# Expert weights in one transfer of 16 KB rows each, and weight columns read with a stride of four words

## The chip, the core and the metric

One core of a Trainium2 chip runs the kernel. The metric is the device time of one execution in microseconds (us). The kernel is a Bass program in which each engine's instruction stream and its semaphores are written out by hand: TensorE (PE; its weight loads are shown as PEld), VectorE (DVE), ScalarE (ACT), GpSimd (POOL) and SyncE (SP), which issues nearly all transfers.

## The reference

The reference is one step of a two-layer backbone on 512 latent tokens (`x_sample`) and 128 context tokens (`x_prompt`), width 1024. Each layer is a mixer (an mLSTM beside grouped attention in the first, latent attention beside a gated recurrence in the second) followed by a mixture of 16 experts, each of which picks its own tokens: 64 latent and 16 context tokens, so 80 rows.

```python
def ec_moe(x, router_w, w_gate, w_up, w_down):
    bsz, n_tok, _ = x.shape
    cap = n_tok * EC_CAPACITY // N_EXPERTS
    aff = jax.nn.softmax(jnp.einsum('btd,de->bte', x, router_w).astype(jnp.float32), axis=-1)
    gate, idx = lax.top_k(jnp.swapaxes(aff, 1, 2), cap)
    bidx = jnp.arange(bsz)[:, None, None]
    xe = x[bidx, idx]
    hid = jax.nn.silu(jnp.einsum('becd,edf->becf', xe, w_gate)) * jnp.einsum('becd,edf->becf', xe, w_up)
    ye = jnp.einsum('becf,efd->becd', hid, w_down) * gate[..., None].astype(x.dtype)
    return jnp.zeros_like(x).at[bidx, idx].add(ye)
```

The gate and up matrices of an expert are 1024 x 512 words, the down matrix is 512 x 1024. Each is 2 MB (2048 KB) in fp32, so the 48 of a layer are some 101 MB. The sum over an expert's 512 hidden columns does not depend on the order in which they are held.

## The kernel before

The program runs in stages: a front stage (modulation vectors, first projection), the first mixer, its attention, an output projection with the routing, the experts, then the same for the second layer and a last norm. The change touches the expert stages, one a layer, built by `experts` inside `out_and_route`.

**Weights.** `EXPERT_ORDER` lists the 48 matrices of a layer in the order in which they are wanted: gate and up of experts 0 and 1, then down of expert 0, gate and up of expert 2, down of 1, and so on. They share eleven SBUF buffers of 128 partitions x 4096 words (`wraw`); `SLOT_OF` says which, `FREED_BY` whose product must be over before a buffer is loaded again. A matrix comes in four transfers (`PARTS`) of 512 KB (`load_piece`, L1402 to L1410; `load_weights`, L1412 to L1414):

- gate and up: partition p gets rows 8p to 8p + 7 of the matrix, 16 KB that lie in a row in HBM; a piece is two of these rows, 4 KB per partition.
- down: piece f gets rows 128f to 128f + 127, one row of 4 KB per partition.

SP issues the first four matrices (`AT_ONCE`) before the output projection (L1638), the next four piece by piece as that projection frees its buffers (L1656), three more between the steps of the routing (`sync_after`), and the other 37 in a loop that waits for `FREED_BY` (L1937 to L1939). Each buffer has a semaphore; `landed(m)` (L1416) is the count at which matrix m is complete, and TensorE waits for that count ahead of the first product with it (L2046, L2072).

**An expert.** GpSimd gathers the expert's 80 rows from `xm_rows` (L1954). TensorE turns them into columns, eight transposes whose operand has a stride of eight words (L1981); ScalarE (L2102) and VectorE (L2176) scale them into `xgT`. `into_hidden(e, h)`, called for h = 0 and 1, multiplies with gate and up: for four k, both matrices, four blocks f of hidden columns and two halves c of a block, a weight load of 64 columns and a matmul of 80 columns (L2053). In fp32 each stands in the trace twice, so a half is 128 weight loads and 128 matmuls. `turn(e + 1)`, the transposes of the next expert, stands between the two halves. ScalarE applies silu (L2129, once an expert), VectorE multiplies into `hidT` (L2202), TensorE multiplies with the down matrix of the expert before (`down`: L1993 for latent and L1999 for context rows, 32 records each), VectorE weighs the result (L2216, L2221) and GpSimd adds it to `x_rows` with a scattered transfer (L1959). VectorE's next L2216 waits until that transfer has landed. TensorE's order is `into_hidden(e, 0)`, `turn(e + 1)`, `into_hidden(e, 1)`, `down(e - 1)`.

Expert 0 runs another way: the weights are the moving operand (`first_hidden`), and its hidden rows are turned by four transposes (`turn_first_hidden`, L2058 to L2062).

```python
for f in range(FB):
    for c in range(0, P, WT):
        at = k * 512 + f * P + c
        mm = pe.matmul(psum[c:c + WT, b, f * CAP:(f + 1) * CAP], wraw[SLOT_OF[m]][:, at:at + WT], rows,
                       start=(k == 0 and f == 0), stop=(k == KD - 1), skip_group_check=True)
```

Of the kernel before, what the change touches and what calls it, by code (L numbers as in the profile page):

```python
# [22 lines left out]
P = 128  # L23
# [28 lines left out]
CAP = CAPS + CAPP  # L52
FB = FF // P
# [41 lines left out]
def build(nc, A, O):  # L95
    ctx = ExitStack()
    with ctx:
        place = {}

        def sb(name, shape, dt=F32):  # L100
            t = ctx.enter_context(nc.sbuf_tensor(name, shape, dt))
            place[name] = nc.sbuf_base - 4 * math.prod(shape[1:])
            return t
# [29 lines left out]
        ident = sb("ident", [P, P])  # L133
        small = sb("small", [P, 640])
        hold = sb("hold", [P, 2, D])
        psum = ctx.enter_context(nc.psum_tensor("psum", [P, 8, 512], F32))

        def bank(n, w=512):
            return psum[:, n, 0:w]
# [1242 lines left out]
        EXPERT_W = ("exp_w_gate", "exp_w_up", "exp_w_down")  # L1382
        EXPERT_ORDER = [(0, 0), (1, 0)]
# [11 lines left out]
        AT_ONCE = 4  # L1395
        LAST_SLOTS = (2, 3, 7, 8)
        wraw = [nc.alloc_sbuf_tensor_at(f"wraw{i}", [P, 4096], F32, offset=place[n] + 4 * at) for i, (n, at) in enumerate(SLOT_AT)]
        PARTS = 4
        SLOT_OF = [m % NSLOT for m in range(3 * NE - 4)] + list(LAST_SLOTS)
        FREED_BY = [max([x for x in range(m) if SLOT_OF[x] == SLOT_OF[m]], default=None) for m in range(3 * NE)]  # L1400

        def load_piece(sp, l, m, i, ready):  # L1402

            n, e = EXPERT_ORDER[m]
            w = 4096 // PARTS
            if n == 2:
                piece = A[EXPERT_W[n]][l, e].rearrange("(f p) n -> f p n", p=P)[i]
            else:
                piece = A[EXPERT_W[n]][l, e].rearrange("(p k) n -> p (k n)", p=P)[:, i * w:(i + 1) * w]
            sp.dma_start(wraw[SLOT_OF[m]][:, i * w:(i + 1) * w], piece).then_inc(ready[SLOT_OF[m]], 16)  # L1410

        def load_weights(sp, l, m, ready):  # L1412
            for i in range(PARTS):
                load_piece(sp, l, m, i, ready)  # L1414

        def landed(m):  # L1416

            return 16 * PARTS * SLOT_OF[:m + 1].count(SLOT_OF[m])

        def expert_semaphores(l):  # L1420
            return [sem(f"x{l}_w{i}") for i in range(NSLOT)]
# [6 lines left out]
        def out_and_route(l, early, ready, following, x_in, final_w=None):  # L1428
# [102 lines left out]
            def sync_after(sp, selected):  # L1531
                sp.wait_ge(s["lg"], TILES)
                sp.wait_ge(s["st"], 16 * ST)
                load_weights(sp, l, AT_ONCE + 4, ready)
                sp.wait_ge(selected, 1)
                load_weights(sp, l, AT_ONCE + 5, ready)
                sp.wait_ge(s["row0"], 16 * 2)
                sp.wait_ge(s["row1"], 16 * 2)
                sp.wait_ge(s["rowp"], 16)
                load_weights(sp, l, AT_ONCE + 6, ready)  # L1540
# [82 lines left out]
            with nc.Block(f"out_{l}") as block:  # L1623
                @block.sync
                def _(sp):
# [24 lines left out]
                    for k in range(KD):  # L1650
                        if k < KD - 1:
                            sp.wait_ge(s["chunk"], k + 1)
                        else:
                            sp.wait_ge(s["mm"], 2 * TILES)
                        for m in range(2):
                            load_piece(sp, l, AT_ONCE + 2 * (k // PARTS) + m, k % PARTS, ready)  # L1656
                    then["sync"](sp)

                @block.tensor
                def _(pe):  # L1660
# [21 lines left out]

                    PROMPT_STEPS = [(k, h) for k in range(PARTS) for h in range(2)] + [(k, h) for h in range(2) for k in range(PARTS, KD)]

# [212 lines left out]
        def experts(l, ready, routed, following, x_in, final_w=None):  # L1897
# [9 lines left out]
            hid, sg = cs(FF), cs(FF + 256)  # L1907
# [3 lines left out]
            WT = 64  # L1911
# [11 lines left out]
            def hidden_banks(e):  # L1923
                return (5, 3) if e % 2 else (2, 6)

            def down_banks(e):
                return (4, 7) if e < NE - 1 else (2, 6)
# [49 lines left out]
            def tensor(pe):  # L1977
# [25 lines left out]
                def first_hidden():  # L2003
# [5 lines left out]
                    for m in (0, 1):  # L2009
                        pe.wait_ge(ready[m], landed(m))  # L2010
# [27 lines left out]
                def into_hidden(e, h):  # L2038
                    both = (PLACE_OF[0, e], PLACE_OF[1, e])
                    if h == 0:  # L2040
                        pe.wait_ge(s["xca"], e + 2)
                        pe.wait_ge(s["xcd"], e + 2)
                        if e >= 2:
                            pe.wait_ge(s["hid"], e - 1)
                        for m in both:
                            pe.wait_ge(ready[SLOT_OF[m]], landed(m))  # L2046
                    for k in range(4 * h, 4 * h + 4):
                        rows = xgT[:, e % 2, k, :]
                        for m, b in zip(both, hidden_banks(e)):
                            for f in range(FB):  # L2050
                                for c in range(0, P, WT):
                                    at = k * 512 + f * P + c
                                    mm = pe.matmul(psum[c:c + WT, b, f * CAP:(f + 1) * CAP], wraw[SLOT_OF[m]][:, at:at + WT], rows,  # L2053
                                                   start=(k == 0 and f == 0), stop=(k == KD - 1), skip_group_check=True)
                    if h:
                        mm.then_inc(s["mm"], 2)

                def turn_first_hidden():  # L2058
                    pe.wait_ge(s["hid"], 1)
                    for f in range(FB):  # L2060
                        mm = pe.transpose(bank(6)[:, f * CAP:(f + 1) * CAP], hid[0:CAP, f * P:(f + 1) * P], ident[0:CAP, 0:CAP])
                    mm.then_inc(s["hT"], 1)  # L2062

                def down(e):
                    m = PLACE_OF[2, e]
                    if e:
                        pe.wait_ge(s["hid"], e + 1)
                    else:
                        pe.wait_ge(s["hs"], 4)
                    if 0 < e < NE - 1:  # L2070
                        pe.wait_ge(s["ys"], e)
                    pe.wait_ge(ready[SLOT_OF[m]], landed(m))  # L2072
                    b, bp = down_banks(e)
                    for f in range(FB):
                        pair = [wraw[SLOT_OF[m]][:, f * D + c * 512:f * D + (c + 1) * 512] for c in range(2)]
                        samples(b, hidT[e % 2][:, f, :], pair, f == 0, f == FB - 1)
                        mm = prompts(bp, hidT[e % 2][:, f, :], pair, f == 0, f == FB - 1)
                    mm.then_inc(s["mm"], 1)
# [3 lines left out]
                for e in range(1, NE):  # L2082
                    into_hidden(e, 0)
                    if e == 1:
                        turn_first_hidden()
                    elif e < NE - 1:
                        turn(e + 1)
                    into_hidden(e, 1)
                    if e == 1:
                        turn(2)  # L2090
                    down(e - 1)
# [964 lines left out]
        ready = expert_semaphores(0)  # L3056
# [10 lines left out]
        ready = expert_semaphores(1)  # L3067
# [57 lines left out]
```

## Time and profile before

| | |
|---|---|
| median of 3 runs | 1393.1 us (1390.18 to 1395.51) |
| profiled execution | 1392.07 us |
| its span, first to last instruction | 1390.3 us |
| mean granted TensorE clock | 0.981 |
| TensorE busy | 1289.3 us, 93% |
| VectorE, ScalarE, GpSimd busy | 665.8, 491.9, 280.4 us |
| weight loads busy (beside the matmuls) | 955.2 us |
| DMA | 334.27 MB in 105827 packets |

A busy time is the union of an engine's records; records of TensorE overlap, since column halves work side by side and matmuls are pipelined. "Idle before" is the engine's idle time ahead of a group, and what stands behind the arrow is what released it; "issue" means that the profile shows nothing that it waited for. A DMA share of 1 means that all 16 DMA engines had packets under way.

### The profile page before, as it was taken

To read this page: it belongs to the slowest core of one execution; us is meant where nothing else is said; L and a number is where in the kernel's file an instruction comes from. 1 tells how busy PE (TensorE), PEld (TensorE's weight loads), DVE (VectorE), ACT (ScalarE), POOL (GpSimd) and SP (SyncE) were. 2 spreads that over 40 slices of the span, in tenths; PEclk is the share of its full clock that TensorE was granted. 3 is DMA by queue.
4 is the path that set the end of the run, shared out by engine and by line. 5 is a ranking of instruction groups with operands and counts; after the bars stand their busy time and mean duration, and the time that the engine had idled before them with its cause. 6 is when DMAs were issued, how large, how long until landed. Compare 5 with 4: busy or idle time off the path is not lost. (4 is left out here: it accounts for less than half of the span.)

```text
span 1390.3 us, 34498 instructions
## 1 busy us (share of the span) xinstructions
PE 1289.3 (93%) x14873; PEld 955.2 (69%) x14873; DVE 665.8 (48%) x1574; ACT 491.9 (35%) x1131; POOL 280.4 (20%) x239
## 2 busy tenths in 40 slices
PE   5999998879899999999989999989999999999996
PEld 1755566756687577777768999555578576777773
DVE  1535614677635243333345646956654433333336
ACT  2723213766423211111125468665533321111113
POOL 0000103596101011111110030645400201111101
PEclk7999999999999999999998999999999999999997
DMA  9688861041448999999982012050065999999985
GB/s 362 233 318 336 334 225 47 5 167 46 157 195 320 365 368 377 375 375 368 369 314 57 1 65 70 1 227 1 1 245 197 391 344 374 376 373 378 376 299 182
DMA packets 105827, 334.27 MB, mean 240 GB/s; under 512 B 23182, under 2 KB 29164, under 8 KB 99532
## 3 DMA queue, kind: packets, MB, share of 16 engines
q1 hardware_dynamic: 99276, 310.11, 59.0%
q0 software_dynamic: 5824, 19.86, 6.1%
q8 instruction: 117, 1.92, 0.6%
q10 hardware_dynamic: 576, 2.10, 0.4%
q14 instruction: 34, 0.28, 0.1%
HBM read 308.13 MB, written 23.89 MB: 239 GB/s over the span
## 5 line engine op out<-in xcount | busy, mean ns | idle before, releaser
L2053 PE MATMUL psum<-proj,wraw 128*64 128x80 f32 x7680 | 285.6, 234 | 14.8 <-issue 14.5
L2053 PEld LDWEIGHTS psum<-proj,wraw 128*64 128x64 f32 x7680 | 272.7, 137 | 32.1 <-issue 29.7
L2102 ACT ACTIVATE proj<-psum,proj 128x64 f32<-128x64 f32 x232 | 67.3, 395 | 289.8 <-PE psum L1981 289.8
L1993 PE MATMUL psum<-wraw,proj 128*32 128x512 f32 x1152 | 156.0, 596 | 2.2 <-ACT proj L2108 1.2
L1959 POOL DMA_INDIRECT x_rows<-modrow,idx x30 | 42.8, 1428 | 430.6 <-DVE modrow L2221 430.6
L2216 DVE SCALAR_TENSOR_TENSOR modrow<-psum,proj 64x512 f32<-64x512 f32 x60 | 44.9, 749 | 132.0 <-PE psum L1999 131.6
L1336 POOL TENSOR_SCALAR ring<-ring,small 128x640 f32<-128x640 f32 x48 | 90.2, 1883 | 40.3 <-DVE small L1275 39.9
L1999 PE MATMUL psum<-wraw,proj 128*16 128x256 f32 x1152 | 96.4, 379 | 1.4 <-issue 0.9
L2176 DVE TENSOR_SCALAR proj<-psum,proj 128x64 f32<-128x64 f32 x232 | 55.7, 317 | 85.4 <-PE psum L1981 85.4
L1999 PEld LDWEIGHTS psum<-wraw,proj 128*16 128x16 f32 x1152 | 35.5, 97 | 80.5 <-issue 73.6
L1266 DVE TENSOR_REDUCE small<-psum 128x1 f32<-128x640 f32 (+1 forms) x80 | 57.3, 716 | 53.8 <-PE psum L1241 53.4
L421 PE MATMUL psum<-ring_rounded,xT_rounded 128*128 128x512 f32 (+1 forms) x200 | 76.6, 383 | 3.2 <-DVE xr_rounded L638 3.2
L423 PE MATMUL psum<-ring_rounded,xr_rounded 128*128 128x512 f32 (+1 forms) x200 | 74.0, 370 | 0.0
L422 PE MATMUL psum<-ring_rounded,xT_rounded 128*128 128x512 f32 (+1 forms) x200 | 73.9, 370 | 0.0
L1665 PE MATMUL psum<-ring_rounded,proj_rounded 128*128 128x512 f32 x160 | 65.4, 409 | 1.8 <-DVE xT_rounded L1793 1.5
L2202 DVE TENSOR_TENSOR proj<-proj,psum 128x320 f32<-128x320 f32 x30 | 14.6, 488 | 108.2 <-ACT proj L2129 108.2
L1667 PE MATMUL psum<-ring_rounded,xT_rounded 128*128 128x512 f32 x160 | 63.5, 397 | 0.0
L1666 PE MATMUL psum<-ring_rounded,proj_rounded 128*128 128x512 f32 x160 | 62.8, 392 | 0.0
L1993 PEld LDWEIGHTS psum<-wraw,proj 128*32 128x32 f32 x1152 | 38.1, 110 | 35.7 <-issue 12.9
L1310 ACT ACTIVATE ring<-psum,small 128x640 f32<-128x640 f32 x64 | 50.8, 794 | 25.0 <-DVE small L1269 21.0
L2221 DVE SCALAR_TENSOR_TENSOR modrow<-psum,proj 16x256 f32<-16x256 f32 x120 | 57.7, 481 | 1.8
L1210 PE MATMUL psum<-ident,ring 128*128 128x128 f32 x320 | 46.9, 278 | 9.7 <-POOL ring L1336 7.0
(524 smaller groups left out, 2366.3 us busy)
## 6 DMA issues: line engine op xcount, KB each, us to landing
wraw<-in_exp_w_gate_dram SPq DMA_DIRECT2D x128, 512.0 KB
wraw<-in_exp_w_up_dram SPq DMA_DIRECT2D x128, 512.0 KB
wraw<-in_exp_w_down_dram SPq DMA_DIRECT2D x128, 512.0 KB
ring<-in_ada_w_dram SPq DMA_DIRECT2D x29, 1024.0 KB, 7.1
hold<-in_ada_w_dram SPq DMA_DIRECT2D x14, 1024.0 KB, 6.7
ring<-in_ev_w_in_dram SPq DMA_DIRECT2D x4, 2048.0 KB, 12.5
xr<-x_rows SPq DMA_DIRECT2D x15, 512.0 KB, 6.6
proj<-in_ada_w_dram SPq DMA_DIRECT2D x5, 1024.0 KB, 8.3
```

The source lines that it names most:

```text
L421: pe.matmul(bank(n % UB, w), xTh[:, k, tok], mv[:, k, :], start=(k == 0), stop=False)
L422: pe.matmul(bank(n % UB, w), xTh[:, k, tok], mv_low[:, k, :], start=False, stop=False)
L423: mm = pe.matmul(bank(n % UB, w), xTl[:, t, k, :], mv[:, k, :], start=False, stop=(k == KD - 1))
L1336: pool.tensor_scalar(Pb[u % NB][:, 0:w], Pb[u % NB][:, 0:w], rr[:, u % NB:u % NB + 1], None, ALU.mult).then_inc(s["n"], 1)
L1665: pe.matmul(bank(u % 4), xh[:, t % 2, k, :], wv_high[:, k, cut], start=first, stop=False)
L1666: pe.matmul(bank(u % 4), xh[:, t % 2, k, :], wv_low[:, k, cut], start=False, stop=False)
L1667: return pe.matmul(bank(u % 4), x_low, wv_high[:, k, cut], start=False, stop=last)
L1993: mm = pe.matmul(psum[quad(q, 32), b, :], xs[:, quad(q % 2, 32)], pair[q // 2], start=first, stop=last)
L1999: mm = pe.matmul(psum[quad(q, CAPP), b, 0:QP], xs[:, CAPS:CAP], pair[q // 2][:, q % 2 * QP:(q % 2 + 1) * QP], start=first, stop=last)
L2053: mm = pe.matmul(psum[c:c + WT, b, f * CAP:(f + 1) * CAP], wraw[SLOT_OF[m]][:, at:at + WT], rows, start=(k == 0 and f == 0), stop=(k == KD ...
L2102: ins = act.activation(xgT[:, e % 2, k, lo:hi], bank(0)[:, k * CAP + lo:k * CAP + hi], ACT.Identity, scale=scale_of[:, c, k:k + 1], bias=s ...
L2221: return dve.scalar_tensor_tensor(out=y[CAPS:CAP, q * QP:(q + 1) * QP], in0=psum[rows, down_banks(e)[1], 0:QP], scalar=gd[rows, 1, e:e + 1 ...
```

## The change

```diff
+        IN_PIECES = range(AT_ONCE, AT_ONCE + 4)
...
             n, e = EXPERT_ORDER[m]
             w = 4096 // PARTS
-            if n == 2:
-                piece = A[EXPERT_W[n]][l, e].rearrange("(f p) n -> f p n", p=P)[i]
-            else:
-                piece = A[EXPERT_W[n]][l, e].rearrange("(p k) n -> p (k n)", p=P)[:, i * w:(i + 1) * w]
+            piece = A[EXPERT_W[n]][l, e].rearrange("(p k) n -> p (k n)", p=P)[:, i * w:(i + 1) * w]
             sp.dma_start(wraw[SLOT_OF[m]][:, i * w:(i + 1) * w], piece).then_inc(ready[SLOT_OF[m]], 16)

         def load_weights(sp, l, m, ready):
-            for i in range(PARTS):
-                load_piece(sp, l, m, i, ready)
+
+            n, e = EXPERT_ORDER[m]
+            sp.dma_start(wraw[SLOT_OF[m]][:, :], A[EXPERT_W[n]][l, e].rearrange("(p k) n -> p (k n)", p=P)).then_inc(ready[SLOT_OF[m]], 16)

         def landed(m):

-            return 16 * PARTS * SLOT_OF[:m + 1].count(SLOT_OF[m])
+            return sum(16 * (PARTS if i in IN_PIECES else 1) for i in range(m + 1) if SLOT_OF[i] == SLOT_OF[m])
...
                                 for c in range(0, P, WT):
-                                    at = k * 512 + f * P + c
-                                    mm = pe.matmul(psum[c:c + WT, b, f * CAP:(f + 1) * CAP], wraw[SLOT_OF[m]][:, at:at + WT], rows,
+                                    at = k * 512 + c * FB + f
+                                    mm = pe.matmul(psum[c:c + WT, b, f * CAP:(f + 1) * CAP], wraw[SLOT_OF[m]][:, at:at + (WT - 1) * FB + 1:FB], rows,
                                                    start=(k == 0 and f == 0), stop=(k == KD - 1), skip_group_check=True)
...
-                        mm = pe.transpose(bank(6)[:, f * CAP:(f + 1) * CAP], hid[0:CAP, f * P:(f + 1) * P], ident[0:CAP, 0:CAP])
+                        mm = pe.transpose(bank(6)[:, f * CAP:(f + 1) * CAP], hid[0:CAP, f::FB], ident[0:CAP, 0:CAP])
```

A matrix comes in one transfer, 16 KB in a row per partition; the four that the output projection's buffers hold back (m = 4 to 7, `IN_PIECES`) still come in four pieces each. The down matrix is laid out like the others: partition p holds its rows 4p to 4p + 3. For its product block f of the hidden columns must be the columns 4p + f, so gate and up weights are read from every fourth word, and the four transposes of expert 0 read their operand so too.

On SP, where the routing meets the expert stage of the first layer, these rows stood before (names are destination<-source, then the shape and how often; `wraw` numbers tell the buffers apart):

```order
L1410 DMA wraw_64<-in_exp_w_up_dram 128x1024
L1410 DMA wraw_65<-in_exp_w_down_dram 128x1024
L1410 DMA wraw_66<-in_exp_w_gate_dram 128x1024 x4
L1410 DMA wraw_67<-in_exp_w_up_dram 128x1024 x4
L1410 DMA wraw_68<-in_exp_w_down_dram 128x1024 x4
L1932 DMA proj<-mod_rows 64x512 x2
```

and these stand there now:

```order
L1408 DMA wraw_64<-in_exp_w_up_dram 128x1024
L1408 DMA wraw_65<-in_exp_w_down_dram 128x1024
L1413 DMA wraw_66<-in_exp_w_gate_dram 128x4096
L1413 DMA wraw_67<-in_exp_w_up_dram 128x4096
L1413 DMA wraw_68<-in_exp_w_down_dram 128x4096
L1931 DMA proj<-mod_rows 64x512 x2
```

The pieces stay as they were; twelve transfers of 1024 words per partition have become three of 4096, ahead of the same small loads. No transfer has changed its place.

## Rows read from the trace of the kernel before

**Rows 1.** The page: span and the transfer queues (packets, MB, share of 16 engines).

```profile
span 1390.3 us, 34498 instructions
...
DMA packets 105827, 334.27 MB, mean 240 GB/s; under 512 B 23182, under 2 KB 29164, under 8 KB 99532
...
q8 instruction: 117, 1.92, 0.6%
```

**Rows 2.** Windows: engines' busy us (instructions), PEclk, DMA share, GB/s.

```profile
15.00:20.00 5.00, 3.56 (x16) 0.22 (x16) 0.00 (x0) 0.00 (x0) 0.00 (x0) 0.57 1.01 428
380.00:390.00 10.00, 10.00 (x49) 8.17 (x48) 4.78 (x13) 4.68 (x7) 0.00 (x0) 1.00 1.02 401
550.00:600.00 50.00, 49.00 (x1005) 36.44 (x997) 17.46 (x45) 8.25 (x27) 7.02 (x6) 1.00 1.03 374
1355.00:1360.00 5.00, 5.00 (x77) 2.31 (x76) 0.49 (x1) 0.44 (x1) 0.00 (x0) 1.00 0.03 7
```

**Rows 3.** Timeline of TensorE: start us, length us, records, [idle before <-releaser].

```profile
584.50 4.65 PE L2053 MATMUL psum<-proj,wraw 128*64 128x80 f32 x128
589.08 1.11 PE L1981 MATMUL psum<-ident,proj 80*128 80x80 f32 x8
...
600.00 3.81 PE L2053 MATMUL psum<-proj,wraw 128*64 128x80 f32 x102
604.48 1.18 PE L2053 MATMUL psum<-proj,wraw 128*64 128x80 f32 x26 [0.67 <-issue]
...
606.64 3.47 PE L2053 MATMUL psum<-proj,wraw 128*64 128x80 f32 x93
611.15 1.46 PE L2053 MATMUL psum<-proj,wraw 128*64 128x80 f32 x35 [1.04 <-issue]
```

**Rows 4.** Waits of TensorE: total us, times, longest us.

```profile
PE psum L2053 <- issue: 14.5, 19, 2.0
```

**Rows 5.** Timeline of ScalarE, both expert stages, line L2129 alone.

```profile
497.22 0.44 ACT L2129 ACTIVATE proj<-psum 128x320 f32<-128x320 f32 x1 [2.64 <-PE psum L2053]
...
708.57 0.44 ACT L2129 ACTIVATE proj<-psum 128x320 f32<-128x320 f32 x1 [14.31 <-PE psum L2053]
...
1142.66 0.44 ACT L2129 ACTIVATE proj<-psum 128x320 f32<-128x320 f32 x1 [2.77 <-PE psum L2053]
...
1355.88 0.44 ACT L2129 ACTIVATE proj<-psum 128x320 f32<-128x320 f32 x1 [13.88 <-PE psum L2053]
```

**Rows 6.** Timeline of SP's queue: first and last of 20 unbroken matrices.

```profile
550.67 5.00 SPq L1410 DMA_DIRECT2D wraw<-in_exp_w_gate_dram  x4
...
671.73 8.58 SPq L1410 DMA_DIRECT2D wraw<-in_exp_w_up_dram  x4
```

**Rows 7.** Sources: min/median/max ns of one, first and last start, shapes.

```profile
L2053 PEld LDWEIGHTS psum<-proj,wraw x7680: 132/137/137, 468.9 to 1355.5; 128*64 128x64 f32 x197
...
L1981 PEld LDWEIGHTS psum<-ident,proj x240: 182/205/208, 466.1 to 1335.9; 80*128 80x128 f32 x112, 64*128 64x128 f32 x8
...
L2365 PEld LDWEIGHTS psum<-ident,keep x1: 137/137/137, 713.8 to 713.8; 92*128 92x128 f32 x1
...
L1466 PEld LDWEIGHTS psum<-proj,xT x160: 186/192/192, 390.9 to 1088.3; 128*128 128x128 f32 x160
...
L1557 PE MATMUL psum<-xr,proj x32: 1097/1097/1109, 444.5 to 1096.3; 128*64 128x512 f32 x32
...
L1993 PE MATMUL psum<-wraw,proj x1152: 589/592/617, 454.7 to 1365.3; 128*32 128x512 f32 x192
...
L1999 PE MATMUL psum<-wraw,proj x1152: 379/379/391, 464.2 to 1365.9; 128*16 128x256 f32 x192
```

**Rows 8.** Source L1959, the scatters that add an expert's result.

```profile
DMA to landing us min/median/max: 5.1/8.5/9.1
```

**Rows 9.** Timeline of GpSimd and VectorE in one expert.

```profile
555.76 1.42 POOL L1959 DMA_INDIRECT x_rows<-modrow,idx  x1 [14.11 <-DVE modrow L2221]
...
567.52 1.51 DVE L2216 SCALAR_TENSOR_TENSOR modrow<-psum,proj 64x512 f32<-64x512 f32 x2 [4.30 <-PE psum L1999]
```

## Prediction

> **What bounds the kernel now.** I read the page first: the span is 1390.3 us, the execution it belongs to took 1392.07 us, so 1.8 us lie around the span [rows 1]. The median of the runs shown is 1393.1 us, 1.0 us above that execution. Everything the change touches lies in the two expert stages, about 455 to 725 us and 1100 to 1366 us. Next come the stretches [rows 2]: from 550 to 600 us TensorE is busy 49.00 of 50 us and the DMA engines' share is 1.03, so both look full, and the question is which of them sets the pace.
>
> The timeline of TensorE answers it [rows 3]. One expert starts at 584.50 us and the next at 600.00 us: 15.50 us, made of a first half of the gate and up products (128 records in 4.58 us, to 589.08), eight transposes, the second half, and the product with the down matrix. The expert after it has two pauses, 0.67 us before 604.48 and 1.04 us before 611.15, both inside a half. The program has no wait there: a half's only waits stand ahead of its first product. The waits view puts 19 such pauses and 14.5 us in the L2053 group down to "issue" [rows 4], which is nothing the profile shows; no wait of L2053 for a weight transfer exists. The two pauses are 26 + 93 matmul records and 8 transposes apart, 127 weight loads with their matmuls. The page has a queue "instruction" with 117 packets and 1.92 MB, 16 KB each, in a program of 34498 instructions [rows 1]: 56 bytes an instruction, so a packet holds some 290, or 145 such pairs. I therefore read the pauses as late instruction fetches, made late by full DMA engines. That reading is mine; no row names it.
>
> How large they are: ScalarE's step L2129, once an expert, runs at 497.22 and 708.57 us, 13 experts apart, and at 1142.66 and 1355.88 us [rows 5]. That is 211.35 and 213.22 us against 13 x 15.50 = 201.5 less some 1.0 for the last expert, which has no transposes. So TensorE loses 10.9 + 12.7 = **about 24 us in the two stages**, and the weights themselves never keep it waiting. At the end of the second stage the DMA share is 0.03 from 1355 to 1360 us [rows 2], before the last down product: all has landed.
>
> **The change, part by part.**
>
> *Fewer and longer transfers.* Of 48 matrices a layer 44 go in one transfer. SP issues 16 + 44 = 60 instead of 192 a layer. In the middle of the stage SP issues without a break: 20 matrices between 550.67 and 671.73 + 8.58 = 680.31 us [rows 6], 6.48 us each, while TensorE takes one in 15.50 / 3 = 5.17 us. The lead of eleven buffers is what pays the difference. So SP is held up by its queue, not by its own work, and 264 fewer issues are worth **0**.
>
> *Rows of 16 KB.* The nearest rows: loads with 4 KB rows ran at 401 GB/s with a share of 1.02 (380 to 390 us), loads of the modulation weights with 8 KB rows at 428 GB/s with 1.01 (15 to 20 us) [rows 2]. Per engine that is 4096 B in 0.167 us and 8192 B in 0.309 us; straight on, 16384 B take 0.59 us. A matrix is 32 rows of 4 KB per engine now, 5.33 us, and 8 rows of 16 KB later, 4.75 us: 0.6 us less, or 0.4 if it stops at the 8 KB rate. The supply becomes 6.48 - 0.6 = 5.9 us a matrix, still over 5.17, so the engines stay full nearly throughout and TensorE's pauses stay. The transfers' earlier end is hidden behind TensorE's own work. The cost is bounded below by -24 us (all pauses go) and above by the delays priced under the rivals. I take -1: the engines' work falls by a tenth, but their share stays near 1.
>
> *Columns with a stride of four words.* The weight loads of L2053 (7680, 137 ns each [rows 7]) read every fourth word. The nearest rows are the transposes of L1981, whose operand has a stride of eight words: 205 ns for 128 columns, against 137 ns for the contiguous transpose at L2365, but only 13 ns over the 192 ns of an ordinary contiguous load of 128 columns at L1466. An ordinary load is thus already slow enough that a single strided read hardly lengthens it: 13 ns on 128 columns, 7 on 64. Is there room for 7 ns? The two column halves work side by side, and a half takes 2 x 4580 / 128 = 72 ns per pair. Its matmul of 80 columns needs 67: a matmul of 512 columns takes 592 ns at L1993 and one of 256 takes 379 [rows 7], 0.83 ns a column. Between ordinary loads of 64 and 128 columns lie 192 - 137 = 55 ns, 0.86 a column, so the stream of 64 columns takes 55, strided 62. It stays under 67: **0**. The bounds are 0 below (a longer read gives no gain) and +200 above, by the matmul of L1557 (first rival); I take the lower end because L1981 is a load, as these are, and L1557 is not.
>
> Here a page speaks against the change. The strided moving operand of L1557 takes 1097 ns for 512 columns where the contiguous one takes 592 [rows 7]: a stride of eight words can double a read. The Trainium skill, page "SBUF — State Buffer", section "Door 1: The DMA port swizzle", says that SBUF has lines of 16 bytes, that full rate needs at least two hits in a line, and that each access crossing to a new line costs. A stride of four words is exactly one hit a line, so by that rule these loads fall in the slow class, and the sum would be the first rival's 1590 if the penalty is L1557's. L1557 agrees with the rule.
>
> *Which rows sit where.* Partition p now holds down rows 4p to 4p + 3, and hidden column 4c + f goes to row c of block f; the down product reads as before. L2061 has four strided transposes a layer, 8 x 68 ns at most: 0.5 us, once beside other work, taken as 0. The four matrices in pieces keep 4 KB rows. Two of them, down matrices, now read HBM rows 16 KB apart as gate and up always did: 0.
>
> **Sum.** 1392.1 - 1 = 1391.1 for the profiled execution, 1392.1, say 1392, with the 1.0 us that the median lies above it.
>
> **The rivals.** About 0.5% (7 us) is what a measurement of this kernel can tell from no change.
>
> 1. *Strided loads at the price of L1557* (slower, chance 0.14). If an ordinary load reads its operand twice per column as the matmul seems to, the stream goes from 55 to 55 x (1097 - 166) / (592 - 166) = 120 ns, 166 ns being what 592 and 379 leave as fixed. The pair then takes some 125 ns per half, 62 per record for 36, so 7680 x 26 = +200 us at most, 1590. The point from which it decides is 67 ns of stream, and just above it 3 ns per half cost 7680 x 1.5 = +12 us. Full price 0.08, small price 0.06.
>
> 2. *Longer packets hold up the small ones* (slower, chance 0.24). A fetch or a row of a gather that has to wait its turn behind a weight packet waits 0.59 us, not 0.17: +0.43 us. The stages have 30 x 328 / 128 = 77 fetches; on the 19 pauses of [rows 4] this is +8 us, on all 77 +33 us: 1400 to 1425. The scatters of 80 rows, five per engine, land in 8.5 us at the median and 5.1 at best [rows 8], so full engines may add 3.4 us. The one issued at 555.76 lands at 564.3 and VectorE needs it at 567.52 [rows 9]: 3.2 us of slack, of which 5 x 0.43 = 2.2 us leave some. Against: an instruction packet took 0.6% of 16 x 1390.3 us over 117 packets, 1.14 us [rows 1], twice the 0.59 of a packet its size alone. So it shared the engine while it moved, and may do so with longer packets as well. The deep form: an engine moves all eight rows of a transfer before it turns to another queue. Then a fetch's wait grows from 8 x 0.17 to 8 x 0.59 us, +3.4 us: 77 x 3.4 = +260 us, 1650; chance 0.04 within the 0.24, since by it five rows would have waited up to 8 x 0.17 = 1.3 us each already, 6.7 us where 3.4 are seen. The Trainium skill, page "DMA: Bandwidth & Descriptors", section "Queues, rings and completion order", says that an engine drains a whole packet, typically 9 to 17 descriptors, before it switches queues, which would be this form.
>
> 3. *Faster queues ease the fetches* (faster, chance 0.24). A tenth less DMA time lets the lead last longer, and half or all of the 24 us of pauses go: 1380 or 1369.
>
> 4. *Rows are cut back to 4 KB packets.* Then nothing changes but SP's issues, 1393. The page speaks against it: 99532 packets lie under 8 KB of 105827, and the 6295 others are about the 48 x 128 rows of 8 KB, so longer rows stay whole. It is part of "same".
>
> **How the numbers follow.** My forecast, pauses as now, has 0.38 with rival 4 inside; rivals 1, 2 and 3 have 0.14, 0.24, 0.24. Small prices within 7 us belong to "same": 0.02 of rival 1, 0.04 of rival 2 and 0.04 of rival 3. That gives faster 0.20, same 0.48, slower 0.32. The range leaves out the full price of rival 1 (0.08), the deep form of rival 2 (0.04) and half of the deepest gains (0.03): 1374 to 1428. The forecast's own range is 1386 to 1398.
>
> **What would show it.** Right: L2053's loads at 140 to 145 ns, 128 matmuls still in 4.6 us, an undisturbed expert in 15.5 us, 33792 packets fewer (88 x 384), SP no longer issuing without break, 20 to 25 us of pauses. Rival 1 shows as a half longer than 4.6 us without a pause in it; rival 2 as longer "issue" pauses or landings over 10 us of L1959; rival 3 as 13 experts in less than 205 us. Any half above 5 us throughout would prove the forecast wrong.

## The result and the profile after

The changed kernel takes 1560.3 us at the median (1556.85 to 1563.23), 1.120 times the kernel before (95% interval 1.117 to 1.123), 168 us more. The forecast was 1392 us and the range 1374 to 1428.

The page of the changed kernel: span, engines, packets, and the groups of the gate and up products (L2052, which was L2053; busy us, mean ns of one, idle before).

```profile
span 1558.1 us, 34234 instructions
...
PE 1474.5 (95%) x14873; PEld 1146.4 (74%) x14873; DVE 670.3 (43%) x1574; ACT 492.3 (32%) x1131; POOL 280.9 (18%) x239
...
DMA packets 67809, 334.23 MB, mean 215 GB/s; under 512 B 18958, under 2 KB 24940, under 8 KB 50252
...
q8 instruction: 117, 1.92, 0.5%
...
L2052 PEld LDWEIGHTS psum<-proj,wraw 128*64 128x64 f32 x7680 | 464.7, 216 | 15.0 <-issue 12.7
L2052 PE MATMUL psum<-proj,wraw 128*64 128x80 f32 x7680 | 473.4, 284 | 0.0
```

Against [rows 1] 38018 packets are gone, 33792 of them by the longer rows of the 88 matrices, and 4224 that were under 512 B, which is 16 for each of the 264 transfers fewer. The bytes are the same, so the long rows stay whole in the engines. The weight loads of L2052 take 216 ns on average where they took 137, and there is no idle time before their matmuls any more. The timeline of TensorE for one expert, as [rows 3]:

```profile
602.42 7.88 PE L2052 MATMUL psum<-proj,wraw 128*64 128x80 f32 x128
610.23 1.11 PE L1980 MATMUL psum<-ident,proj 80*128 80x80 f32 x8
611.28 7.88 PE L2052 MATMUL psum<-proj,wraw 128*64 128x80 f32 x128
619.09 1.07 PE L1992 MATMUL psum<-wraw,proj 128*32 128x512 f32 x8
...
624.39 0.83 PE L2052 MATMUL psum<-proj,wraw 128*64 128x80 f32 x10
```

The first half now starts at 602.42 us and ends at 610.23: 7.81 us for 128 records against 4.58. The second is as long, the transposes between and the product with down, 619.09 to 624.39, are what they were. An expert takes 21.97 us instead of 15.50, without a pause in it. The arithmetic closes: 60 halves x 3.23 us = +194 us, less the 24 us of pauses that have gone, is +170 us; the spans differ by 167.8. The sources of the two kinds of strided weight loads (min/median/max ns), as [rows 7]:

```profile
L2052 PEld LDWEIGHTS psum<-proj,wraw x7680: 192/217/218, 469.8 to 1523.2; 128*64 128x64 f32 x197
...
L1980 PEld LDWEIGHTS psum<-ident,proj x240: 182/206/208, 466.9 to 1494.6; 80*128 80x128 f32 x112, 64*128 64x128 f32 x8
```

The transposes at L1980, strided before and after, have not moved (206 ns). The ordinary loads went from 137 to 217 ns for 64 columns, more than the transposes need for 128.

The windows, as [rows 2] (busy us of PE, PEld, DVE, ACT, POOL; clock, DMA share, GB/s), and SP's queue, as [rows 6]:

```profile
380.00:390.00 10.00, 10.00 (x49) 8.15 (x48) 5.51 (x15) 4.68 (x7) 0.00 (x0) 1.00 1.02 437
550.00:600.00 50.00, 50.00 (x746) 40.85 (x748) 12.13 (x31) 5.96 (x19) 4.67 (x4) 1.00 0.78 292
650.00:700.00 50.00, 50.00 (x748) 42.51 (x748) 12.27 (x34) 6.58 (x22) 7.03 (x6) 1.00 0.85 329
```

```profile
602.55 0.33 SPq L1413 DMA_DIRECT2D wraw<-in_exp_w_up_dram  x1
619.20 0.33 SPq L1413 DMA_DIRECT2D wraw<-in_exp_w_down_dram  x1
619.58 0.43 SPq L1413 DMA_DIRECT2D wraw<-in_exp_w_gate_dram  x1
624.52 0.33 SPq L1413 DMA_DIRECT2D wraw<-in_exp_w_up_dram  x1
```

The first weights, 16 KB rows now, come at 437 GB/s with a share of 1.02, where 4 KB rows had 401: the transfers are faster. In the middle of the stage the engines are no longer full (0.78 to 0.85 against 1.03), because TensorE frees buffers more slowly, and SP issues a matrix in 0.33 us and waits for TensorE in between.

### The profile page after: what moved, and what is told of

The parts are those of the page before. It is cut to its first block and busy times, and to the rows that moved or that the text cites. A ratio compares the mean times of both kernels' runs of the same rounds, so it can differ in the third digit from the quotient of the medians.

```text
span 1558.1 us, 34234 instructions
## 1 busy us (share of the span) xinstructions
PE 1474.5 (95%) x14873; PEld 1146.4 (74%) x14873; DVE 670.3 (43%) x1574; ACT 492.3 (32%) x1131; POOL 280.9 (18%) x239
## 5 line engine op out<-in xcount | busy, mean ns | idle before, releaser
L2052 PEld LDWEIGHTS psum<-proj,wraw 128*64 128x64 f32 x7680 | 464.7, 216 | 15.0 <-issue 12.7
L2052 PE MATMUL psum<-proj,wraw 128*64 128x80 f32 x7680 | 473.4, 284 | 0.0
L1992 PE MATMUL psum<-wraw,proj 128*32 128x512 f32 x1152 | 149.4, 595 | 1.2 <-ACT proj L2107 1.2
L1998 PE MATMUL psum<-wraw,proj 128*16 128x256 f32 x1152 | 86.4, 379 | 0.6 <-ACT proj L2112 0.6
L2128 ACT ACTIVATE proj<-psum 128x320 f32<-128x320 f32 x30 | 13.2, 440 | 195.7 <-PE psum L2052 195.7
L421 PEld LDWEIGHTS psum<-ring_rounded,xT_rounded 128*128 128x128 f32 x200 | 37.5, 188 | 26.0 <-issue 16.4
```

The lines of the kernel that those rows point to most:

```text
L421: pe.matmul(bank(n % UB, w), xTh[:, k, tok], mv[:, k, :], start=(k == 0), stop=False)
L1992: mm = pe.matmul(psum[quad(q, 32), b, :], xs[:, quad(q % 2, 32)], pair[q // 2], start=first, stop=last)
L1998: mm = pe.matmul(psum[quad(q, CAPP), b, 0:QP], xs[:, CAPS:CAP], pair[q // 2][:, q % 2 * QP:(q % 2 + 1) * QP], start=first, stop=last)
```

## The experiments

All spans and traces are of single executions; a ratio is against runs of the kernel before on the same chip, with its 95% interval. The diffs below show of a changed line the part that matters, without its indentation and the semaphore count at its end. Four kernels ran first, to take the change apart.

**e1_stride_only**: the columns alone, on the kernel before.

```diff
-            if n == 2:
-                piece = A[EXPERT_W[n]][l, e].rearrange("(f p) n -> f p n", p=P)[i]
-            else:
-                piece = A[EXPERT_W[n]][l, e].rearrange("(p k) n -> p (k n)", p=P)[:, i * w:(i + 1) * w]
+            piece = A[EXPERT_W[n]][l, e].rearrange("(p k) n -> p (k n)", p=P)[:, i * w:(i + 1) * w]
...
-                                    at = k * 512 + f * P + c
+                                    at = k * 512 + c * FB + f
...
-wraw[SLOT_OF[m]][:, at:at + WT]
+wraw[SLOT_OF[m]][:, at:at + (WT - 1) * FB + 1:FB]
...
-hid[0:CAP, f * P:(f + 1) * P]
+hid[0:CAP, f::FB]
```

> The transfers of before (four pieces of 4 KB rows), with the strided columns and the down rows to match. Theory S (the strided weight loads are the whole loss): a half of 128 records takes 7.8 us as in the changed kernel, not 4.58, and the time is that of the changed kernel, 1555 to 1570 us. Rival D (the 16 KB rows have a part in the loss or take part of it back): over 8 us from the changed kernel either way; if the whole loss came from the long rows, the time is about 1393 us and a half stays at 4.58 us.

1559.7 us, ratio 1.118 (1.113 to 1.123). Its page:

```profile
span 1555.1 us, 34498 instructions
...
L2050 PEld LDWEIGHTS psum<-proj,wraw 128*64 128x64 f32 x7680 | 464.7, 216 | 15.0 <-issue 12.7
L2050 PE MATMUL psum<-proj,wraw 128*64 128x80 f32 x7680 | 473.4, 284 | 0.0
```

Both groups are those of the changed kernel to the last digit. With the old transfers the loss is that of the changed kernel: the stride alone makes it.

**e2_rows_only**: the transfers alone, on the changed kernel.

```diff
-                                    at = k * 512 + c * FB + f
+                                    at = k * 512 + f * P + c
...
-at:at + (WT - 1) * FB + 1:FB
+at:at + WT
...
-hid[0:CAP, f::FB]
+hid[0:CAP, f * P:(f + 1) * P]
```

> The transfers of the change (16 KB rows, one transfer a matrix), columns contiguous as before; hidden columns therefore meet other rows of the down matrix, so the experts' sums are of other products, and the work is the same. Theory S: halves of 4.58 us come back and the time is within 24 us of before, 1369 to 1400 us. If longer packets hold up instruction fetches and scatters, the pauses inside halves grow from 24 to 32 to 57 us and the time is 1400 to 1425 us; if the faster transfers ease the fetches, the pauses shrink and it is 1369 to 1385 us.

1412.8 us, ratio 1.013 (1.008 to 1.018). Undisturbed experts take 15.5 us again, and yet the kernel is 18 us slower than before. The waits of TensorE (total us, times, longest us), two pauses of its timeline, and the landing of the scatters:

```profile
PE psum L2052 <- issue: 26.2, 26, 2.3
```

```profile
578.16 0.49 PE L2052 MATMUL psum<-proj,wraw 128*64 128x80 f32 x6 [1.70 <-issue]
...
584.73 0.77 PE L2052 MATMUL psum<-proj,wraw 128*64 128x80 f32 x15 [0.94 <-issue]
```

```profile
DMA to landing us min/median/max: 5.0/10.8/11.7
```

The pauses grew from 14.5 us in 19 [rows 4] to 26.2 us in 26, and the scatters land in 10.8 us where they took 8.5 [rows 8]. From the first to the last L2129 the two stages take 487.8 us where they took 471.3, so 16.5 of the 18 us are lost there. This is the second rival, at the place and about the size that it gave.

**e3_whole_down4** and **e4_stride_two**, both with the reference's result. e3: columns contiguous, down in one transfer of four 4 KB rows per partition. e4: columns with a stride of two words, down in two 8 KB rows.

```diff
 # e3, load_weights of the changed kernel
+            if n == 2:
+                sp.dma_start(wraw[SLOT_OF[m]][:, :].rearrange("p (f n) -> p f n", f=FB), A[EXPERT_W[n]][l, e].rearrange("(f p) n -> p f n", p=P))
 # e4, the same place, and the columns
+            if n == 2:
+                sp.dma_start(wraw[SLOT_OF[m]][:, :].rearrange("p (a n) -> p a n", a=2), A[EXPERT_W[n]][l, e].rearrange("(a p b) n -> p a (b n)", a=2, b=2))
...
-                                    at = k * 512 + c * FB + f
+                                    at = k * 512 + f // 2 * 256 + c * 2 + f % 2
...
-at:at + (WT - 1) * FB + 1:FB
+at:at + (WT - 1) * 2 + 1:2
```

> One transfer a matrix, gate and up with 16 KB rows, down with four 4 KB rows per partition as before, so that columns stay contiguous and the result is that of the reference. Theory S: halves of 4.58 us, and the same gain or loss as the rows-only kernel to two thirds, since two of three matrices have long rows: within 24 us of before. Rival (the number of transfers matters, not the rows): the same time as the rows-only kernel within 3 us.

> Columns with a stride of two words, down with two 8 KB rows per partition, else the change. Theory L (what costs is that each read enters a new 16-byte piece of SBUF): two reads fall into each piece, so a load costs at most a little over a contiguous one: half at 4.58 us, loads at 137 ns, time within 24 us of before. Theory N (any stride but one costs): half at 7.8 us and 1555 to 1570 us. In between (a cost by bytes of distance): half at 5.5 to 6.5 us, 1440 to 1500 us.

e3: 1410.7 us, ratio 1.010 (1.005 to 1.015). e4: 1409.4 us, 1.009 (1.006 to 1.013). The loads of e4, and its waits:

```profile
L2058 PEld LDWEIGHTS psum<-proj,wraw x7680: 135/138/143, 466.8 to 1372.3; 128*64 128x64 f32 x197
```

```profile
PE psum L2058 <- issue: 23.7, 29, 1.7
```

138 ns against 137: a stride of two words costs nothing that shows here. Whether its stream itself is longer can't be told from e4, as anything below the 67 ns of the matmul is hidden. What e4 loses goes with its pauses, 23.7 us in 29; e3 has 24.9 us in 26. Theory S for e3 held in its bound of 24 us, not in its size: two thirds of what e2 loses are some 12 us, and e3 lost 17. It came within 3 us of e2, as its rival had it, by which the number of transfers matters. These four kernels therefore don't tell a row's length from a transfer's size; e8 below does.

The next three tell why the load is slow, in one run each. **e5_wide_strided** and **e6_wide_contig** set `WT = 128` in the changed kernel and in the one before; **e7_stride_eight** reads every eighth word in the kernel before.

```diff
 # e5, e6
-            WT = 64
+            WT = 128
 # e7
-                                    at = k * 512 + f * P + c
+                                    at = k * 512 + 2 * f + c // WT
-at:at + WT
+at:at + (WT - 1) * 8 + 1:8
```

> The changed kernel with 128 columns to a weight load instead of 64 in each of two column halves: half as many loads and matmuls, 64 records to a half, one load at a time. Theory T (an ordinary load reads its operand twice, 0.95 ns for each read that enters a new piece, whoever else loads): 128 columns take 128 x 1.9 = 243 ns, a half 64 x 0.245 = 15.7 us, loads at 320 to 340 ns, time about 2035 us. Theory H (the loads of the two column halves share one reader, which gives each half every second turn): alone, a load of 128 columns takes 128 x 0.95 = 122 ns, a half about 8 us, loads at 205 ns, time about 1575 us.

> The kernel before with 128 columns to a weight load, as the control of the wide strided one. Both theories: loads at 192 ns, a stream of 110 ns and some 3 more, a half of 64 x 0.113 = 7.2 us, with that 60 x 2.6 = 157 us more less the 24 us of pauses: about 1525 us.

> The kernel before with columns read at a stride of eight words (32 bytes) and nothing else; hidden columns therefore meet other rows of the down matrix, so the experts' sums are of other products. Theory L (a new 16-byte piece for each read, at any distance): the same as a stride of four: half at 7.8 us, loads at 217 ns, 1555 to 1570 us. Rival (the price grows with distance): half above 9 us, over 1640 us.

e5: 2031.1 us, e6: 1519.8, e7: 1565.7, against 1395.1 of before. The halves of e5 in the timeline, a window of it, and the loads of e6 and e7:

```profile
621.26 15.25 PE L2052 MATMUL psum<-proj,wraw 128*128 128x80 f32 x64
636.30 1.27 PE L1980 MATMUL psum<-ident,proj 80*128 80x80 f32 x8
637.36 15.14 PE L2052 MATMUL psum<-proj,wraw 128*128 128x80 f32 x64
```

```profile
600.00:650.00 50.00, 50.00 (x255) 45.39 (x254) 7.73 (x23) 4.51 (x16) 2.33 (x2) 0.60 0.36 140
```

```profile
L2053 PEld LDWEIGHTS psum<-proj,wraw x3840: 186/192/233, 469.7 to 1483.0; 128*128 128x128 f32 x192
```

```profile
L2053 PEld LDWEIGHTS psum<-proj,wraw x7680: 194/218/229, 468.2 to 1529.2; 128*64 128x64 f32 x197
```

From 621.26 to 636.30 us the half took 15.04 us, so a strided load of 128 columns takes 15.04 / 64 = 0.235 us, 1.84 ns a column. That is what the changed kernel has in each of two column halves (2 x 7810 / 128 = 122 ns for 64 columns, 1.91 a column). So the halves do not share a reader: theory T stands, theory H is out. In e6, contiguous, a half takes 7.21 us (614.30 to 621.51), 0.113 us a load. The distance matters little beyond four words: 218 ns at eight, and a half of 7.94 us (602.04 to 609.98).

e6 tells something of the pauses too. Its page, and a window:

```profile
span 1517.9 us, 26818 instructions
...
q8 instruction: 88, 1.44, 0.4%
```

```profile
550.00:600.00 50.00, 50.00 (x489) 41.28 (x481) 15.06 (x36) 5.52 (x18) 6.77 (x6) 1.00 0.98 350
```

Half as many loads and matmuls are 7680 instructions fewer, and with them 29 packets of the queue "instruction" are gone (in e5 30, 117 to 87): some 256 instructions a packet of 16 KB, or 128 loads with their matmuls. So these packets carry TensorE's instructions. The pauses of the kernel before keep to that grid. From 486.90 us on in its first expert stage there are ten, before 509.46, 527.98, 546.60, 572.21, 578.50, 604.48, 611.15, 661.32, 686.83 and 692.86 us, and counted in TensorE's matmul records they stand 382, 382, 509, 127, 509, 127, 1018, 509 and 127 apart: 3, 3, 4, 1, 4, 1, 8, 4 and 1 times 127.3.

**e12_stride_three** reads every third word in the kernel before.

```diff
-                                    at = k * 512 + f * P + c
+                                    at = k * 512 + 40 * (2 * f + c // WT)
-at:at + WT
+at:at + (WT - 1) * 3 + 1:3
```

> The kernel before with columns read at a stride of three words (12 bytes) and nothing else; the products are of other columns. Theory L with T (each ordinary load reads its operand twice, 0.95 ns per entered 16-byte piece): 64 columns enter 48 pieces, so a stream takes 2 x 48 x 0.95 = 91 ns, a pair 94 to 96 ns per half, a half 6.1 us, loads at 170 to 185 ns, time 1393 + 60 x 1.53 - 24 = about 1461 us. Rival (a stride that is not one or two costs its full price at once): half 7.8 us and 1560 us.

1437.9 us in one run, 41 above before where 68 were expected. Loads, and two halves:

```profile
L2053 PEld LDWEIGHTS psum<-proj,wraw x7680: 164/175/183, 468.0 to 1400.0; 128*64 128x64 f32 x197
```

```profile
564.92 5.86 PE L2053 MATMUL psum<-proj,wraw 128*64 128x80 f32 x128
...
576.01 5.86 PE L2053 MATMUL psum<-proj,wraw 128*64 128x80 f32 x128
581.80 1.11 PE L1981 MATMUL psum<-ident,proj 80*128 80x80 f32 x8
```

From 576.01 us the half took 5.79 us, to the transposes at 581.80: 90 ns a pair where 94 to 96 were expected. The price follows the 16-byte pieces: 90 ns for 48 pieces and 122 ns for 64 are 1.88 and 1.91 ns a piece. 60 x 1.21 us less the 24 us of pauses are +49; the spans differ by 45 (1435.4 against 1390.3). The pauses of the group were down to 0.8 us, beside a DMA share of 1.03 from 550 to 600 us.

The last four are about the pauses. **e8_whole_rows4**: one transfer a matrix, rows of 4 KB. **e9_halves_rows8**: two transfers, 8 KB rows, stride two. **e11_rows2**: the kernel before with eight transfers of 2 KB rows.

```diff
 # e8, gate and up in load_weights (down as in e3)
+                sp.dma_start(wraw[SLOT_OF[m]][:, :].rearrange("p (a n) -> p a n", a=4), A[EXPERT_W[n]][l, e].rearrange("(a p b) n -> p a (b n)", a=4, b=2))
 # e9, load_weights, for a in (0, 1)
+                    piece = A[EXPERT_W[n]][l, e].rearrange("(a p b) n -> a p (b n)", a=2, b=2)[a]  # down
+                    piece = A[EXPERT_W[n]][l, e].rearrange("(p k) n -> p (k n)", p=P)[:, a * 2048:(a + 1) * 2048]  # gate, up
 # e11, load_weights, for i in range(8)
+                    piece = A[EXPERT_W[n]][l, e].rearrange("(f p) n -> f p n", p=P)[i // 2][:, i % 2 * 512:(i % 2 + 1) * 512]  # down
+                    piece = A[EXPERT_W[n]][l, e].rearrange("(p k) n -> p (k n)", p=P)[:, i * 512:(i + 1) * 512]  # gate, up
```

> One transfer a matrix as in the change, but every row 4 KB (gate and up rows taken from HBM in another order, so the products are of other rows; same work), columns contiguous. Theory R (the length of a packet is what delays the fetches): pauses in the into-hidden group 14 to 16 us, time that of before within 4 us. Theory Q (a 2 MB transfer lets SP put far more bytes ahead in the queue, and that delays the fetches): pauses 24 to 27 us, about 1410 us, and scatters land in over 10 us.

> Two transfers of 1 MB a matrix with 8 KB rows for all, stride-two columns, the reference's result. Theory R: pauses between those of 4 KB and 16 KB rows, 16 to 21 us, 1396 to 1404 us. Theory Q: the same place between, as a transfer is half as large; so this run does not tell the two apart by itself, but the one-transfer kernel with 8 KB down rows (1409 us) against it does: under R it differs by the two thirds of the weights that go from 16 to 8 KB.

> The kernel before with eight transfers of 2 KB rows for a matrix instead of four of 4 KB. Theory R: a fetch waits less for its turn, pauses under 14 us; but a 2 KB row takes more time for its bytes, so supply per matrix goes from 6.5 to over 7 us, and if the lead of eleven buffers runs out TensorE waits for weights: between 1385 and 1420 us. Theory Q: pauses under 14 us too, as less is queued ahead. A time under 1386 us would be a version that beats both kernels.

e8: 1394.6 us, ratio 1.000 (0.999 to 1.002). e9: 1398.3, 1.004 (1.002 to 1.005). e11: 1408.1, 1.010 (1.008 to 1.012). The waits of the into-hidden group in e8, e9 and e11:

```profile
PE psum L2058 <- issue: 15.5, 21, 1.8
```

```profile
PE psum L2060 <- issue: 17.1, 26, 1.3
```

```profile
PE psum L2058 <- issue: 14.1, 19, 1.7
...
PE psum L2058 <- DMA wraw<-in_exp_w_up_dram: 8.2, 4, 3.3
```

Pauses of 14.1, 14.5 (before), 15.5 (e8), 17.1 and 26.2 us go with rows of 2, 4, 4, 8 and 16 KB. e8 has the transfer size of e2 and the time of before, so it is the length of a row and not the size or number of the transfers. The landings of the scatters go the same way, 8.2, 8.5, 8.6, 9.3 and 10.8 us at the median; theory Q had asked for over 10 us in e8. The growth is not in proportion to the share of long rows: e3, with a third of its matrices in 4 KB rows, has 24.9 us. e11 was expected under 14 us of pauses and has 14.1, so it gains nothing on them, and it loses to its slow rows, 363 GB/s from 550 to 600 us where before had 374: for the first time TensorE waits for a weight transfer (8.2 us of the 14 lost). None of these beats the kernel before.

**e10_short_down** and **e13_short_all**: the kernel before with 256-byte rows for the down matrices, and for all matrices, past the eleventh; the products then use what the buffers hold.

```diff
+            if n == 2 and m >= NSLOT:   # e13: if m >= NSLOT
+                w2 = 64
+                sp.dma_start(wraw[SLOT_OF[m]][:, i * w:i * w + w2], piece[:, 0:w2])
```

> The kernel before, but the down matrices past the eleventh are asked for with 256-byte rows, a sixteenth of their bytes (the products read what the buffers still hold; TensorE's work is the same). Theory F (the pauses are fetches made late by full DMA engines): DMA share in the middle of the stage falls under 0.9, the pauses go to under 5 us, and the time falls by 15 to 25 us, to 1368 to 1378. Rival (the pauses belong to TensorE itself or to the gathers): pauses stay at 14 us and the time within 5 us of before.

> The kernel before, but all matrices past the eleventh are asked for with 256-byte rows (the products read what the buffers still hold; TensorE's work is the same). Theory F (the pauses are instruction fetches made late by full DMA engines): DMA share in the middle of the stage under 0.6, pauses in the into-hidden group under 4 us, time 15 to 25 us under before, 1368 to 1378. Rival (they are TensorE's own): 12 to 15 us of pauses stay and the time is within 6 us of before.

e10: 1388.9 us, 0.996 (0.994 to 0.998); its waits and a window:

```profile
PE psum L2057 <- issue: 12.2, 16, 1.8
```

```profile
550.00:600.00 50.00, 49.75 (x1016) 36.88 (x1016) 17.97 (x46) 8.71 (x28) 7.02 (x6) 1.00 0.96 318
```

Under 0.9 and under 5 us of pauses were expected. The load fell less than I meant it to, to a share of 0.96, and the pauses to 12.2 us: it settled nothing. e13: 1370.0 us, 0.982 (0.979 to 0.984):

```profile
PE psum L2057 <- issue: 0.5, 1, 0.5
```

```profile
550.00:600.00 50.00, 50.00 (x1066) 38.86 (x1068) 19.37 (x53) 10.60 (x35) 8.59 (x8) 1.00 0.38 72
```

With a share of 0.38 and TensorE's work unchanged 0.5 us of pauses are left, and 26 us are gone from the time. From the first to the last L2129 the two stages take 27.7 us less. The pauses are made by the DMA engines' load.

## Why the prediction was wrong

**What bounds the kernel** was right: TensorE's own stream, with 24 us of pauses. e13 gives 26 us back when the load goes, and no weight was late. That the pauses are late instruction fetches is still an inference, as no row shows a pause ending with a fetch. For it speak the packets of e5 and e6, which carry TensorE's instructions, the grid of whole packets on which the pauses stand (128 pairs a packet, where the forecast had worked out 145), and that they go with the load (e13) or where TensorE takes longer over its instructions (e12 has 0.8 us of them at a share of 1.03). How large they are was read as 24 us for 13 of 15 steps a stage; e13 gave back 27.7 over all of them.

**The stride** is the step that failed, and with it the forecast. The step said: the nearest row is L1981, 13 ns over an ordinary contiguous load of 128 columns, so the stream of 64 columns goes from 55 to 62 ns, stays under the matmul's 67, and costs 0. Measured is a pair of 122 ns for 72, +194 us in 60 halves. The comparison mixed two kinds of load. L1981 stands 240 times in the trace for 240 transposes, the ordinary products twice for each matmul of the program. Within its own kind a transpose goes from 137 (L2365) to 205 ns for 128 columns, and the four of expert 0, whose operand the change itself made strided, from 140 to 219. That is 0.5 to 0.6 ns a column more; if a contiguous transpose streams at half of an ordinary load's 0.86 ns, which no run shows, it comes to some 0.96. I read the 205 against the other kind's 192. The ordinary load has 1.9 ns a column for 0.86 (e5, e7), much as L1557's moving operand does: (1097 - 166) / 512 = 1.82. That row had the right price, and I put it aside because it was not a load. The cause, that fp32 products read each operand twice, agrees with the size of a load in e5, e7 and e12, which it gave within 7%, but it was not taken apart by itself. The time of e12 it gave less well, +68 us for the +41 measured: the pair came at 90 ns, below the 94 to 96 expected. What e1 shows is that the stride makes the loss; why a strided load costs what it does is argued.

**The rule of lines of 16 bytes** (the Trainium skill, page "SBUF — State Buffer", section "Door 1: The DMA port swizzle"), that full rate needs two hits in a line, agrees with the runs: a stride of two words (two hits a line) costs nothing that shows in e4, three costs 90 ns a pair, four 122, eight 124. The same note puts the stride that is free at four fp32 words; here four is slow, and the measurement decides.

**Rival 1** is what happened, priced at +200 us and given 0.08: 7680 x 26 ns against 7680 x 25.2 ns measured. Its time of 1590 us kept the pauses, which went with the slower products; so 1560. The range left it out by choice of chance.

**The long rows** were priced at -1 us with rival 2 beside them at +8 to +33. e2 gives +18 us (1.013). The price per row fits: five rows of a scatter at +0.43 us each are +2.2 us, and they landed in 10.8 us for 8.5; with 8 KB rows (e9) five times 0.14 are +0.7, and they landed in 9.3. What failed is the likelier case: that an instruction packet of 1.14 us shares its engine was taken to mean that it would not wait longer. The speed of 16 KB rows was forecast at 0.59 us a row; 437 GB/s at 1.02 are 0.61. The deep form, a whole transfer of eight rows ahead of each fetch, did not come: the scatters would have lost far more than 2.3 us, and e8, one transfer of 32 rows per engine, costs nothing. So the packet that an engine drains before it turns to another queue (the Trainium skill, page "DMA: Bandwidth & Descriptors", section "Queues, rings and completion order") is here nearer one row than one transfer's share, as far as the scatters and e8 can tell.

**In the changed kernel** none of the long rows' loss shows: e1 without them takes 1559.7 us, the change 1560.3. The scatters land later all the same, in 10.7 us for the 8.5 of e1, but no wait of VectorE for them shows, as in the kernel before. That the pauses are gone fits a TensorE that draws its instructions more slowly (a half in 7.8 us). SP's fewer issues were worth 0, as forecast: e8 has them too and takes 1.000 of before. The strided transposes of expert 0 were put at 0.5 us at most; their matmuls went from 233 to 283 ns each, 0.4 us for all eight.

## What to carry to other kernels

Before a layout saves transfers by a strided weight column, count how many 16-byte pieces a load enters: a stride of two fp32 words cost nothing that showed here, one of four made the loads 1.9 ns a column and the kernel 12% slower. Take the price from a row of the same kind of product, never from a transpose. And where TensorE runs through short instructions beside full DMA engines, longer rows are not free even if they move faster: compare 4 and 16 KB with the work held fixed.

## What the runs showed of the hardware beyond that

In e5, where a matmul of 67 ns at full clock comes every 235 ns, the granted clock of the stretch from 600 to 650 us is 0.60 as a mean, so mostly the lower level of 1.2 GHz. In the half that starts at 621.26 us, windows of 2 us show it at 1.00 up to 627 us and at 0.50 from 629 on, in the middle of the same strided products. The 25 loads before 627 us take 330 ns at the median, and so do the 32 after 628.7. The strided read does not go by that clock.

Engines that are full do not make a pause by themselves. In e6 their share is 0.98 from 550 to 600 us and in e12 1.03, and the products have no pause in the one and 0.8 us in the other. What the load costs hangs on how fast TensorE runs through its instructions too: a pair every 113 ns in e6, every 45 in e12 (90 in each of two column halves) and every 36 in the kernel before.
